# Softmax of a banded attention stage: subtract and row sum on DVE over four heads, one exponential over 1024 columns on ACT

## The chip, the cores and the metric

The program runs on 1 core of a Trainium2 chip. Its time is the device time of one execution in microseconds (us); where several executions are given it is their median. PE is TensorE, DVE is VectorE, ACT is ScalarE, POOL is GpSimd and SP is SyncE, which issues most DMAs.

## What is computed

The kernel is one inference step of a decoder layer. Only its prompt attention matters here: 1024 tokens, 16 query heads of width 64, 4 key/value heads, each block of 128 queries looking at its own 128 keys and the 128 before them. Everything is float32. From the reference:

```python
s = jnp.einsum('...qkgd,...skd->...kgqs', q, k).astype(jnp.float32) * (HEAD_DIM ** -0.5)
s = jnp.where(valid, s, jnp.float32(NEG))
m = jnp.maximum(jnp.max(s, axis=-1), sink)
p = jnp.exp(s - m[..., None])
denom = jnp.sum(p, axis=-1) + jnp.exp(sink - m)
probs = (p / denom[..., None]).astype(v.dtype)
return jnp.einsum('...kgqs,...skd->...qkgd', probs, v)
```

Around it stand a modulation stage before, and attention of the sample tokens, convolution, merge, output projection and a sparse expert layer behind.

## The kernel before, in words

The program is a row of stages, each a block in which every engine has an instruction list written out by hand in order; an engine runs its list strictly in that order and waits on semaphores. The next stage begins when all engines have finished the one before. The change lies in `qkv_attn_stage`, which handles 8 blocks (i = 0 to 7) of 128 tokens as a pipeline. While the attention of block i runs, the query/key/value projection of block i + 2 is done in pieces between its matmuls.

The four heads that share one key/value head form a group g (0 to 3). Their scores are one tile of 128 x 1024: 128 queries by 4 heads x 256 keys. Two tiles S0 and S1 in SBUF take the groups in turn. For each group the work goes round the engines:

- PE `score` (L698) writes the scores to the one PSUM tile psS.
- DVE `soft_group` (L610 to L621) scales and masks them into S, takes the row maxima mx of the four heads, takes the maximum with the sink, forms nm = -mx and ds_ = sink - mx.
- ACT `exp_group` (L416, L418) makes four exponentials of 256 columns, one for each head, each with the head's nm as bias and with its row sum written to rsum; then a small one of ds_ into es.
- DVE `normalise` (L627 to L631) adds rsum and es, takes the reciprocal and multiplies S by it.
- PE `turn_probs` (L666) transposes the tile in eight pieces into the one PSUM tile psT; ACT `move_probs` (L389) copies that to PT; after two groups PE `weigh` (L714) multiplies with the values into psO, and ACT `move_attn` (L425) copies the result out.

The same psT also serves the transposes of the normed input, of the queries and of the keys. The order of the lists in one block is what decides the waits. On DVE it is

```python
soft_group(i, 0)
sum_squares(i + 1, rows1)
soft_group(i, 1)
norm_heads(i + 1, rows1)
normalise(i, 0)
rope(i + 1, rows1, qk if rows1 == P else qk_s)
soft_group(i, 2)
normalise(i, 1)
soft_group(i, 3)
normalise(i, 2)
```

and then `make_h(i + 3)` and `normalise(i, 3)`. PE's list, from the second score on, is score(1), a fill of 4 projection matmuls, turn_probs(0), score(2), a fill of 4, turn_probs(1), a fill of 2, score(3), weigh(0), the transposes of the next block's queries, a fill of 4, turn_probs(2), the transposes of the next keys, a fill of 2, score(0) of the next block, a fill of 2, turn_probs(3), a fill of 4, weigh(1), and the transposes of the input of block i + 3. The profile counts each float32 matmul here twice, so a fill of 4 is x8 there.

Of the kernel before, what the change touches and what calls it, by code (L numbers as in the profile page):

```python
# [18 lines left out]
ALU = mybir.AluOpType  # L19
ACT = mybir.ActivationFunctionType  # L20
# [3 lines left out]
AX = mybir.AxisListType.X  # L24

P = 128
# [8 lines left out]
NH, NKV, HD = 16, 4, 64  # L35
GRP = NH // NKV
# [41 lines left out]
def bc(ap, shape):  # L78

    return ap.to_broadcast(shape)  # L80
# [154 lines left out]
def qkv_attn_stage(nc, d, ident, w_qkv, hT, attnT, qk_s, v_s):  # L235
    with ExitStack() as ctx:
        m = Memory(nc, ctx)
# [22 lines left out]
        S = [m.sb(f"S{b}", [P, GRP, 2 * P]) for b in range(2)]  # L260
        PT = [m.sb(f"PT{b}", [P, GRP, 2, P]) for b in range(2)]
        mx = m.sb("mx", [P, NH])
        nm = m.sb("nm", [P, NH])
        ds_ = m.sb("sink_minus_max", [P, NH])
        es = m.sb("exp_sink", [P, NH])
        rsum = m.sb("rsum", [P, NH])
# [17 lines left out]
        scores, scores_moved, soft_step, max_ready, exps = s("scores"), s("scores_moved"), s("soft_step"), s("max_ready"), s("exps")  # L284
        pv_done, attn_moved, den_step, probs = s("pv_done"), s("attn_moved"), s("den_step"), s("probs")
# [12 lines left out]
        def later(i):  # L298

            return i >= 1  # L300

        def use_h(i):

            return i + 1 if i < 2 else 5 + UT * (i - 2)
# [72 lines left out]
        @block.scalar  # L377
        def _(act):
            act.wait_ge(consts, 3)

            def square_x(i, rows):
                act.wait_ge(x_loaded, 16 * (i + 1))
                if later(i):
                    act.wait_ge(psT_full, use_h(i - 1))
                nc.scalar.activation(h[0:rows, :], x[0:rows, :], ACT.Square, accum_out=ss[0:rows, :]).then_inc(x_squared, 1)

            def move_T(dst, src, use):
                act.wait_ge(psT_full, use)
                nc.scalar.activation(dst, src, ACT.Copy).then_inc(psT_free, 1)  # L389

            def move_h(i, rows):
                if later(i):
                    act.wait_ge(qkv_mult, 3 * i)
                    act.wait_ge(hT_copied, i)
                move_T(hTc[:, :, 0:rows], psT[:, :, 0:rows], use_h(i))

            def move_qkv(i, c, rows):
                act.wait_ge(qkv_mult, 3 * i + c + 1)
                if c == 0 and later(i):
                    act.wait_ge(qkv_read, i)  # L400
                    act.wait_ge(v_kept, i)
                nc.scalar.activation(qkv[0:rows, c * 512:(c + 1) * 512], psQ[c % 2][0:rows, :], ACT.Copy).then_inc(qkv_moved, 1)

            def square_qk(i, rows):
                act.wait_ge(qkv_moved, 3 * (i + 1))
                if later(i):
                    act.wait_ge(roped, i)
                nc.scalar.activation(sq[0:rows, :], qkv[0:rows, 0:QKW], ACT.Square).then_inc(qk_squared, 1)

            def exp_group(i, g):  # L410
                act.wait_ge(max_ready, NKV * i + g + 1)
                if g == 0 and later(i):
                    act.wait_ge(den_step, 2 * NKV * i)
                for j in range(GRP):
                    hd = g * GRP + j
                    nc.scalar.activation(S[g % 2][:, j, :], S[g % 2][:, j, :], ACT.Exp, bias=nm[:, hd:hd + 1],  # L416
                                         accum_out=rsum[:, hd:hd + 1]).then_inc(exps, 1)
                nc.scalar.activation(es[:, g * GRP:(g + 1) * GRP], ds_[:, g * GRP:(g + 1) * GRP], ACT.Exp).then_inc(exps, 1)  # L418

            def move_attn(i, pair):  # L420
                act.wait_ge(pv_done, PAIRS * i + pair + 1)
                for c in range(2):
                    g = 2 * pair + c
                    for par in range(2):
                        nc.scalar.activation(attnT[par * HD:(par + 1) * HD, 2 * g:2 * g + 2, tile_cols(i)],  # L425
                                             psO[pair][c * HD:(c + 1) * HD, 2 * par:2 * par + 2, :], ACT.Copy).then_inc(attn_moved, 1)

            def move_probs(i, g):
                if g >= 2 or later(i):
                    act.wait_ge(pv_done, PAIRS * i + g // 2)  # L430
                move_T(PT[g % 2][:], psT[:, :, :].rearrange("p (j b) q -> p j b q", b=2), use_probs(i, g))

            def move_q(i):
                if i:
                    act.wait_ge(scores, NKV * i)
                move_T(qT[:], psT[:, :, :], use_q(i))

            def move_k(i):
                if i:
                    act.wait_ge(band_shifted, 2 * i - 1)  # L440
                move_T(kband[:, :, 1, :], psT[:, 0:NKV, :], use_k(i))

            for i in range(2):
                square_x(i, P)
                move_h(i, P)
                for c in range(3):
                    move_qkv(i, c, P)
                square_qk(i, P)
            square_x(2, P)
            move_q(0)  # L450
            move_k(0)

            def step(i, rows1, rows2, rows3):
                if rows2:
                    move_h(i + 2, rows2)
                exp_group(i, 0)
                if rows3:
                    square_x(i + 3, rows3)
                exp_group(i, 1)
                move_probs(i, 0)  # L460
                if rows2:
                    move_qkv(i + 2, 0, rows2)
                exp_group(i, 2)
                move_probs(i, 1)
                exp_group(i, 3)
                if rows1 == P:
                    move_q(i + 1)
                move_attn(i, 0)
                if rows2:
                    move_qkv(i + 2, 1, rows2)  # L470
                move_probs(i, 2)
                if rows1 == P:
                    move_k(i + 1)
                move_probs(i, 3)
                if rows2:
                    move_qkv(i + 2, 2, rows2)
                    square_qk(i + 2, rows2)
                move_attn(i, 1)
            steps(step)
# [68 lines left out]
        def _(dve):  # L548
# [51 lines left out]
            def soft_group(i, g):  # L600
                st = Steps(dve, soft_step, base=(NKV * i + g) * 3)
                hs = slice(g * GRP, (g + 1) * GRP)
                which = 1 if later(i) else 0
                sink = sinks[:, hs].rearrange("p (a b) -> p b a", b=2)
                slots = lambda x: x[:, hs].rearrange("p (b a) -> p b a", b=2)
                dve.wait_ge(scores, NKV * i + g + 1)
                if g >= 2 or later(i):

                    dve.wait_ge(psT_full, use_probs(i, g - 2) if g >= 2 else use_probs(i - 1, g + 2))
                nc.vector.scalar_tensor_tensor(S[g % 2][:], psS[:], SCALE, bc(mask[:, which, :].unsqueeze(1), [P, GRP, 2 * P]),  # L610
                                               ALU.mult, ALU.add).then_inc(scores_moved, 1)
                dve.wait_ge(scores_moved, NKV * i + g + 1)
                if g == 0 and later(i):
                    dve.wait_ge(exps, NKV * (GRP + 1) * i)
                st.did(nc.vector.tensor_reduce(mx[:, hs], S[g % 2][:], AX, ALU.max))
                st.wait()
                st.did(nc.vector.tensor_tensor(slots(mx), slots(mx), sink, ALU.max))
                st.wait()
                st.did(nc.vector.tensor_scalar(nm[:, hs], mx[:, hs], -1.0, None, ALU.mult))
                st.wait()  # L620
                nc.vector.tensor_tensor(slots(ds_), sink, slots(mx), ALU.subtract).then_inc(max_ready, 1)  # L621

            def normalise(i, g):
                n = NKV * i + g
                hs = slice(g * GRP, (g + 1) * GRP)
                dve.wait_ge(exps, (GRP + 1) * (n + 1))
                nc.vector.tensor_tensor(den[:, hs], rsum[:, hs], es[:, hs], ALU.add).then_inc(den_step, 1)  # L627
                dve.wait_ge(den_step, 2 * n + 1)
                nc.vector.reciprocal(rden[:, hs], den[:, hs]).then_inc(den_step, 1)
                dve.wait_ge(den_step, 2 * n + 2)  # L630
                nc.vector.tensor_tensor(S[g % 2][:], S[g % 2][:], bc(rden[:, hs].unsqueeze(2), [P, GRP, 2 * P]), ALU.mult).then_inc(probs, 1)  # L631

            make_h(0, P)
# [1480 lines left out]
```

## Time and profile before

| | |
|---|---|
| median of 3 runs | 4255.35 us (4254.72 to 4256.46) |
| the profiled execution's own time | 4252.19 us |
| its span, first to last instruction | 4250.4 us |
| mean granted TensorE clock over the span | 0.854 |
| the attention stage's stretch, 165 to 545 us | 380 us, mean granted clock 0.90 |

The span is one execution seen by the profiler; 1.8 us of its own time lie outside the span. The rows of the trace give the start of a group of instructions in us from the span's start, its busy time, the engine, the line, output and input tiles with their shapes, and in square brackets the idle time of the engine just before, with what ended it. The granted clock is 1.00 at 2.4 GHz and 0.50 at 1.2 GHz.

### The profile page before, as it was taken

What the parts mean: (1) busy time and instruction counts of PE and PEld (TensorE: products, weight loads), DVE (VectorE), ACT (ScalarE), POOL (GpSimd) and SP (SyncE); (2) the same over time, 40 slices, a digit from 0 to 9 for tenths busy, and PEclk for the clock granted to TensorE, in tenths of its full rate; (3) what the DMA queues carried; (4) which work ended last, traced back from release to release, by engine and by line L of the source; (5) the groups of instructions that cost most, each with busy time, mean ns of one, the idle gap of its engine ahead of it and who ended that gap; (6) DMA issues with size and microseconds to landing.
All of it is one profiled execution on the core that took longest, in us unless ns stands there. A gap on an engine that the chain in (4) does not pass through costs nothing.

```text
span 4250.4 us, 45011 instructions
## 1 busy us (share of the span) xinstructions
PE 3071.8 (72%) x16270; PEld 1499.4 (35%) x16270; DVE 2561.1 (60%) x6437; ACT 527.6 (12%) x1589; POOL 1106.6 (26%) x1191
## 2 busy tenths in 40 slices
PE   4787769999998866666666666666666666656665
PEld 1343349999994422222212222122222212111111
DVE  1456642222422677777777777777777777767765
ACT  1244421111200100000000000000000000000000
POOL 0111120000000033333333333333333333333332
PEclk8899859999999988888888888888888888878877
DMA  8000011111236399999999999999999999989998
GB/s 320 28 12 10 4 61 66 61 65 64 92 126 246 120 376 417 416 408 416 413 413 413 415 411 414 418 406 417 412 414 412 413 411 413 410 358 414 414 417 341
DMA packets 203076, 1259.98 MB, mean 296 GB/s; under 512 B 27791, under 2 KB 38655, under 8 KB 65727
## 3 DMA queue, kind: packets, MB, share of 16 engines
q0 software_dynamic: 152064, 1107.36, 63.5%
q1 hardware_dynamic: 50810, 150.04, 10.0%
q8 instruction: 113, 1.85, 0.2%
q14 instruction: 89, 0.73, 0.0%
HBM read 1226.42 MB, written 32.93 MB: 296 GB/s over the span
## 4 chain that ended last, share of the span: by engine, by line
DMA 31%; PE 20%; issue 7%; POOL 5%; DVE 2%; ACT 0%; DVEq 0%; POOLq 0%; ACTq 0%
DMA rows<-in_uv,ids 31%; PE acc_peer L1881 11%; PE ps_h_spread L1869 7%; POOL rows L1819 5%; DVE rows L1924 1%; PE ps_query L1359 1%; DMA h2T_now<-h2T_d 1%; PE ps_scores L1379 0%; DVE dots L1924 0%; PE ps_query L1367 0%; ACT qT_p L1394 0%; DVE x_now L1955 0%; DVE acc_peer L1953 0%; DVEq L1935 0%; DVE pair_scores L1444 0%
## 5 line engine op out<-in xcount | busy, mean ns | idle before, releaser
L1924 DVE CUSTOM_DVE_ANT_0 rows<-rows,ps_h_spread 128x1024 f32<-128x1024 f32 x1056 | 1279.9, 1220 | 661.6 <-DMA rows<-in_uv,ids 339.1
L1819 POOL DMA_INDIRECT rows<-in_uv,ids x1056 | 994.2, 941 | 1755.1 <-PE acc_peer L1881 1484.2
L1869 PE MATMUL ps_h_spread<-h_now,ident 32*128 32x512 f32 x4224 | 737.2, 772 | 892.3 <-DVE dots L1924 892.0
L1881 PE MATMUL acc_peer<-rows,coef_spread 128*32 128x512 f32 x4224 | 778.2, 876 | 2.7 <-DVE coef_spread L1941 2.7
L1869 PEld LDWEIGHTS ps_h_spread<-h_now,ident 32*128 32x128 f32 x4224 | 186.1, 206 | 1218.2 <-DVE dots L1924 1152.4
L1881 PEld LDWEIGHTS acc_peer<-rows,coef_spread 128*32 128x32 f32 x4224 | 144.7, 145 | 615.1 <-issue 506.2
L1359 PE MATMUL ps_query<-wide,h2T_now 128*128 128x256 f32 (+1 forms) x1152 | 318.9, 404 | 25.9 <-DMA h2T_now<-h2T_d 15.4
L975 PE MATMUL conv_bank<-hi_part,w_hi 128*128 128x352 f32 x960 | 310.4, 323 | 3.2 <-DVE w_lo L968 3.2
L975 PE MATMUL conv_bank<-h_lo,w_hi 128*128 128x352 f32 x960 | 308.2, 321 | 0.0
L975 PE MATMUL conv_bank<-hi_part,w_lo 128*128 128x352 f32 x960 | 307.9, 321 | 0.0
L1359 PEld LDWEIGHTS ps_query<-wide,h2T_now 128*128 128x128 f32 (+1 forms) x1152 | 199.1, 189 | 271.6 <-issue 233.8
L686 PE MATMUL psQ<-w_qkv,hTc 128*128 128x512 f32 (+1 forms) x432 | 207.9, 624 | 13.6 <-ACT hTc L389 13.6
L968 DVE TENSOR_TENSOR w_lo<-w_raw,w_hi 128x1024 fp32r<-128x1024 f32 x56 | 68.6, 1225 | 232.3 <-ACT w_hi L964 232.1
L1830 ACT ACTIVATE squares<-dots 128x4 f32<-128x4 f32 x264 | 52.9, 200 | 1154.7 <-DVE dots L1924 1154.6
L975 PEld LDWEIGHTS conv_bank<-hi_part,w_hi 128*128 128x128 f32 x960 | 180.6, 188 | 3.3 <-issue 3.3
L975 PEld LDWEIGHTS conv_bank<-h_lo,w_hi 128*128 128x128 f32 x960 | 180.9, 188 | 0.0
L975 PEld LDWEIGHTS conv_bank<-hi_part,w_lo 128*128 128x128 f32 x960 | 180.3, 188 | 0.0
L1581 PE MATMUL psY<-w_out,mT 128*128 128x512 f32 (+1 forms) x288 | 130.9, 611 | 15.2 <-DMA mT<-merged_d 15.2
L686 PEld LDWEIGHTS psQ<-w_qkv,hTc 128*128 128x128 f32 (+1 forms) x432 | 77.8, 192 | 109.9 <-issue 93.7
L1113 POOL COPY conv_new<-u 128x2 f32 (+1 forms) x8 | 1.5, 187 | 415.9 <-DVE u_s L1144 415.9
L1394 ACT ACTIVATE q_sb<-ps_query 128x256 f32<-128x256 f32 (+1 forms) x72 | 27.4, 381 | 621.7 <-PE ps_query L1359 621.7
L964 ACT ACTIVATE w_hi<-w_raw 128x1024 fp32r<-128x1024 f32 x56 | 59.1, 1056 | 293.0 <-PE conv_bank L975 150.7
(208 smaller groups left out, 3211.5 us busy)
## 6 DMA issues: line engine op xcount, KB each, us to landing
w_raw<-in_w_units SPq DMA_DIRECT2D x56, 512.0 KB, 3.6
rows<-in_uv,ids POOLq DMA_INDIRECT x1056, 11.1
wide<-in_w_ada SPq DMA_DIRECT2D x6, 2048.0 KB, 16.7
w_ada<-in_w_ada SPq DMA_DIRECT2D x6, 2048.0 KB, 17.6
gates_d<-gate_tanh SPq DMA_DIRECT2D x16, 528.0 KB, 2.7
gate<-gates_d SPq DMA_DIRECT2D x16, 528.0 KB, 4.1
w_qkv<-in_w_qkv SPq DMA_DIRECT2D x3, 2048.0 KB, 20.0
merged_d<-merged SPq DMA_DIRECT2D x8, 528.0 KB, 5.5
```

What stands on the lines that cost most here:

```text
L686: mm = nc.tensor.matmul(psQ[c % 2][0:rows, :], hTc[:, k, 0:rows], w_qkv[:, k, c * 512:(c + 1) * 512], start=(k == 0), stop=(k == DK - 1))
L964: nc.scalar.activation(self.hi[q][:], self.raw[q][:], ACT.Copy).then_inc(self.hi_ready, 1)
L968: nc.vector.tensor_tensor(self.lo[q][:], self.raw[q][:], self.hi[q][:].bitcast(F32), ALU.subtract).then_inc(self.lo_ready, 1)
L975: mm = nc.tensor.matmul(out, w[:, k, :], x[:, k, cols], start=(k == 0 and n == 0), stop=(k == DK - 1 and n == 2))
L1359: mm = self.nc.tensor.matmul(self.psq[r, :], self.h2T[:, c, r], self.w[:, c, h * 2 * PHALF:(h + 1) * 2 * PHALF], start=(c == 0), stop=(c = ...
L1394: self.nc.scalar.activation(dst, src, ACT.Copy).then_inc(sem, 1)
L1581: mm = nc.tensor.matmul(psY[b][0:rows, c * 512:(c + 1) * 512], mT[b][:, kk, 0:rows], w[:, kk, c * 512:(c + 1) * 512], start=(kk == 0), sto ...
L1819: nc.gpsimd.indirect_dma_start(ring[r][:], None, d["uv"], bass.IndirectOffsetOnAxis(ap=top.idsT[t % 2][:, n:n + 1], axis=0)).then_inc(land ...
L1830: nc.scalar.activation(sq[q % 2][:], a[q % 2][:], ACT.Square, scale=GELU_B ** 0.5).then_inc(squared, 1)
L1869: mm = nc.tensor.matmul(psB[g % 2][:, c * HALF:(c + 1) * HALF], bc(ident[at:at + NS, col:col + 1], [NS, P]), h2[t % 2][at:at + NS, c * HAL ...
L1881: mm = nc.tensor.matmul(acc[NS * i:NS * i + NS, c * HALF:(c + 1) * HALF], spread[q % 4][:, i, :], ring[(G * q + i) % R][:, D + c * HALF:D ...
L1924: nc.vector.tensor_tensor_reduce(ring[r][:, 0:D], ring[r][:, 0:D], psB[g % 2][:], 1.0, 0.0, ALU.mult, ALU.add, a[q % 2][:, i:i + 1]).then_ ...
```

## The change

`soft_group` no longer makes nm. It subtracts the row maxima from the whole tile S on DVE in one instruction of 128 x 1024, and it is this one that releases ACT. `exp_group` then makes one exponential of the whole tile, without bias and without row sums, and the small one of ds_. `normalise` begins with a reduction of the whole tile on DVE that gives the row sums. The counts that the semaphores wait for change with the number of instructions. Nothing is moved to another place in a list.

```diff
--- before.py
+++ after.py
@@ -260,7 +260,6 @@
         S = [m.sb(f"S{b}", [P, GRP, 2 * P]) for b in range(2)]
         PT = [m.sb(f"PT{b}", [P, GRP, 2, P]) for b in range(2)]
         mx = m.sb("mx", [P, NH])
-        nm = m.sb("nm", [P, NH])
         ds_ = m.sb("sink_minus_max", [P, NH])
         es = m.sb("exp_sink", [P, NH])
         rsum = m.sb("rsum", [P, NH])
@@ -410,11 +409,8 @@
             def exp_group(i, g):
                 act.wait_ge(max_ready, NKV * i + g + 1)
                 if g == 0 and later(i):
-                    act.wait_ge(den_step, 2 * NKV * i)
-                for j in range(GRP):
-                    hd = g * GRP + j
-                    nc.scalar.activation(S[g % 2][:, j, :], S[g % 2][:, j, :], ACT.Exp, bias=nm[:, hd:hd + 1],
-                                         accum_out=rsum[:, hd:hd + 1]).then_inc(exps, 1)
+                    act.wait_ge(den_step, 3 * NKV * i)
+                nc.scalar.activation(S[g % 2][:], S[g % 2][:], ACT.Exp).then_inc(exps, 1)
                 nc.scalar.activation(es[:, g * GRP:(g + 1) * GRP], ds_[:, g * GRP:(g + 1) * GRP], ACT.Exp).then_inc(exps, 1)
 
             def move_attn(i, pair):
@@ -611,23 +607,25 @@
                                                ALU.mult, ALU.add).then_inc(scores_moved, 1)
                 dve.wait_ge(scores_moved, NKV * i + g + 1)
                 if g == 0 and later(i):
-                    dve.wait_ge(exps, NKV * (GRP + 1) * i)
+                    dve.wait_ge(exps, NKV * 2 * i)
                 st.did(nc.vector.tensor_reduce(mx[:, hs], S[g % 2][:], AX, ALU.max))
                 st.wait()
                 st.did(nc.vector.tensor_tensor(slots(mx), slots(mx), sink, ALU.max))
                 st.wait()
-                st.did(nc.vector.tensor_scalar(nm[:, hs], mx[:, hs], -1.0, None, ALU.mult))
+                st.did(nc.vector.tensor_tensor(slots(ds_), sink, slots(mx), ALU.subtract))
                 st.wait()
-                nc.vector.tensor_tensor(slots(ds_), sink, slots(mx), ALU.subtract).then_inc(max_ready, 1)
+                nc.vector.tensor_tensor(S[g % 2][:], S[g % 2][:], bc(mx[:, hs].unsqueeze(2), [P, GRP, 2 * P]), ALU.subtract).then_inc(max_ready, 1)
 
             def normalise(i, g):
                 n = NKV * i + g
                 hs = slice(g * GRP, (g + 1) * GRP)
-                dve.wait_ge(exps, (GRP + 1) * (n + 1))
+                dve.wait_ge(exps, 2 * (n + 1))
+                nc.vector.tensor_reduce(rsum[:, hs], S[g % 2][:], AX, ALU.add).then_inc(den_step, 1)
+                dve.wait_ge(den_step, 3 * n + 1)
                 nc.vector.tensor_tensor(den[:, hs], rsum[:, hs], es[:, hs], ALU.add).then_inc(den_step, 1)
-                dve.wait_ge(den_step, 2 * n + 1)
+                dve.wait_ge(den_step, 3 * n + 2)
                 nc.vector.reciprocal(rden[:, hs], den[:, hs]).then_inc(den_step, 1)
-                dve.wait_ge(den_step, 2 * n + 2)
+                dve.wait_ge(den_step, 3 * n + 3)
                 nc.vector.tensor_tensor(S[g % 2][:], S[g % 2][:], bc(rden[:, hs].unsqueeze(2), [P, GRP, 2 * P]), ALU.mult).then_inc(probs, 1)
 
             make_h(0, P)
```

On DVE, from the second group's scores (S1) to the normalised first group (S0) in block 0, the list before is as follows (qkv, sq and rsh belong to the next block's head norm).

```order
L610 SCALAR_TENSOR_TENSOR S1<-psS,mask 128x1024
L615 TENSOR_REDUCE mx<-S1 128x4
L617 TENSOR_TENSOR mx<-mx,sinks 128x4
L619 TENSOR_SCALAR nm<-mx 128x4
L621 TENSOR_TENSOR sink_minus_max<-sinks,mx 128x4
L572 TENSOR_TENSOR sq<-qkv,rsh 128x1280
L574 TENSOR_TENSOR sq<-sq,gain 128x1280
L627 TENSOR_TENSOR den<-rsum,exp_sink 128x4
L629 RECIPROCAL rden<-den 128x4
L631 TENSOR_TENSOR S0<-S0,rden 128x1024
```

The same piece of DVE's list with the change:

```order
L606 SCALAR_TENSOR_TENSOR S1<-psS,mask 128x1024
L611 TENSOR_REDUCE mx<-S1 128x4
L613 TENSOR_TENSOR mx<-mx,sinks 128x4
L615 TENSOR_TENSOR sink_minus_max<-sinks,mx 128x4
L617 TENSOR_TENSOR S1<-S1,mx 128x1024
L568 TENSOR_TENSOR sq<-qkv,rsh 128x1280
L570 TENSOR_TENSOR sq<-sq,gain 128x1280
L623 TENSOR_REDUCE rsum<-S0 128x4
L625 TENSOR_TENSOR den<-rsum,exp_sink 128x4
L627 RECIPROCAL rden<-den 128x4
L629 TENSOR_TENSOR S0<-S0,rden 128x1024
```

The small TENSOR_SCALAR is gone, a TENSOR_TENSOR over 1024 columns stands behind the small ones of the first half, and a TENSOR_REDUCE over 1024 columns stands ahead of the three instructions of the second half. All else keeps its place.

On ACT, the exponentials of the first two groups of a block, with the square of a later block's input (h, ss) between them, stand so before:

```order
L416 ACTIVATE S0,rsum<-S0,nm 128x256 x4
L418 ACTIVATE exp_sink<-sink_minus_max 128x4
L385 ACTIVATE h,ss<-x 128x1024
L416 ACTIVATE S1,rsum<-S1,nm 128x256 x4
L418 ACTIVATE exp_sink<-sink_minus_max 128x4
L389 ACTIVATE PT0<-psT 128x1024
L402 ACTIVATE qkv<-psQ0 128x512
L416 ACTIVATE S0,rsum<-S0,nm 128x256 x4
```

and so with the change:

```order
L413 ACTIVATE S0<-S0 128x1024
L414 ACTIVATE exp_sink<-sink_minus_max 128x4
L384 ACTIVATE h,ss<-x 128x1024
L413 ACTIVATE S1<-S1 128x1024
L414 ACTIVATE exp_sink<-sink_minus_max 128x4
L388 ACTIVATE PT0<-psT 128x1024
L401 ACTIVATE qkv<-psQ0 128x512
L413 ACTIVATE S0<-S0 128x1024
```

Each x4 has become one instruction that neither reads nm nor writes rsum; the order is the same. PE's, POOL's and SP's lists are unchanged.

## Rows read from the trace of the kernel before

**Rows 1.** Windows view: busy us (count) of PE, PEld, DVE, ACT, POOL; clock, DMA share, GB/s.

```profile
165.00:545.00 380.00, 292.47 (x1135) 141.98 (x1136) 231.17 (x333) 171.00 (x449) 57.25 (x68) 0.90 0.04 11
```

**Rows 2.** Who waited for whom from 165 to 545 us: total, times, longest.

```profile
DVE S L610 <- PE psS L698: 91.8, 23, 5.9
...
PE psT L666 <- DVE S L631: 54.5, 17, 9.0
...
DVE den L627 <- ACT exp_sink L418: 1.4, 2, 0.7
```

**Rows 3.** Groups by line and form, 100 to 600 us: busy us, mean ns.

```profile
L416 ACT ACTIVATE S<-S,nm 128x256 f32<-128x256 f32 x128 | 63.4, 497 | 73.1 <-DVE sink_minus_max L621 73.0
...
L631 DVE TENSOR_TENSOR S<-S,rden 128x1024 f32<-128x1024 f32 x32 | 39.2, 1224 | 1.1
...
L416 ACT ACTIVATION_READ_ACCUMULATOR S<-S,nm 128x1 f32 x128 | 24.0, 187 | 0.0
...
L385 ACT ACTIVATE h<-x 128x1024 f32<-128x1024 f32 x7 | 7.3, 1042 | 0.0
```

**Rows 4.** Timeline of DVE, block 3, from its second group's scores.

```profile
319.44 1.23 DVE L610 SCALAR_TENSOR_TENSOR S<-psS,mask 128x1024 f32<-128x1024 f32 x1 [4.25 <-PE psS L698]
320.70 1.22 DVE L615 TENSOR_REDUCE mx<-S 128x4 f32<-128x1024 f32 x1
321.95 0.16 DVE L617 TENSOR_TENSOR mx<-mx,sinks 128x4 f32<-128x4 f32 x1
322.15 0.17 DVE L619 TENSOR_SCALAR nm<-mx 128x4 f32<-128x4 f32 x1
322.35 0.16 DVE L621 TENSOR_TENSOR sink_minus_max<-sinks,mx 128x4 f32<-128x4 f32 x1
322.43 1.49 DVE L572 TENSOR_TENSOR sq<-qkv,rsh 128x1280 f32<-128x1280 f32 x1
...
335.15 1.22 DVE L631 TENSOR_TENSOR S<-S,rden 128x1024 f32<-128x1024 f32 x1
```

**Rows 5.** Timeline of PE in the same block.

```profile
327.04 1.97 PE L666 MATMUL psT<-ident,S 128*128 128x128 f32 x8 [4.02 <-DVE S L631]
328.94 2.08 PE L698 MATMUL psS<-kband,qT 64*128 64x256 f32 x8
330.95 4.49 PE L686 MATMUL psQ<-w_qkv,hTc 128*128 128x512 f32 x8
336.43 1.10 PE L666 MATMUL psT<-ident,S 128*128 128x128 f32 x8 [0.99 <-DVE S L631]
337.37 1.88 PE L686 MATMUL psQ<-w_qkv,hTc 128*128 128x512 f32 x4
339.18 1.14 PE L698 MATMUL psS<-kband,qT 64*128 64x256 f32 x8
...
346.69 1.06 PE L666 MATMUL psT<-ident,S 128*128 128x128 f32 x8
```

**Rows 6.** Timeline of ACT, the same block's last exponentials and third PT copy.

```profile
343.47 0.51 ACT L416 ACTIVATE S<-S,nm 128x256 f32<-128x256 f32 x1 [4.82 <-DVE sink_minus_max L621]
...
348.54 1.02 ACT L389 ACTIVATE PT<-psT 128x1024 f32<-128x1024 f32 x1
```

**Rows 7.** Windows view behind the 4 us wait of rows 5, same columns.

```profile
326.00:332.00 6.00, 4.96 (x18) 3.29 (x19) 5.93 (x7) 1.02 (x1) 0.00 (x0) 0.50 0.01 3
332.00:334.00 2.00, 2.00 (x6) 0.89 (x5) 1.97 (x2) 0.24 (x1) 0.00 (x0) 0.86 0.00 0
```

**Rows 8.** Timeline of PE in block 4: the same two waits.

```profile
376.29 1.40 PE L666 MATMUL psT<-ident,S 128*128 128x128 f32 x8 [4.03 <-DVE S L631]
...
385.68 1.10 PE L666 MATMUL psT<-ident,S 128*128 128x128 f32 x8 [2.01 <-DVE S L631]
```

**Rows 9.** Timeline of PE in block 7: the third turn_probs.

```profile
533.13 1.09 PE L666 MATMUL psT<-ident,S 128*128 128x128 f32 x8 [1.78 <-DVE S L631]
```

**Rows 10.** Timeline of DVE in block 7: the head norm.

```profile
510.82 1.48 DVE L572 TENSOR_TENSOR sq<-qkv,rsh 32x1280 f32<-32x1280 f32 x1 [0.95 <-POOL rsh L505]
```

## The prediction

> **What bounds the kernel now.** I read the windows first, for how much the stage with the change weighs and how full its engines are: 380 us of a span of 4250.4, PE busy 292, DVE 231, ACT 171 at a mean clock of 0.90 [rows 1]. No engine is full, so the waits decide. The list of waits has two rows that face each other: DVE waits 91.8 us for PE's scores, and PE waits 54.5 us for DVE's normalised tile, while DVE waits for the exponentials 1.4 us in all [rows 2]. PE and DVE take turns at being late, ACT is hardly ever waited for. So I went to the timelines, to see in which part of a block each turn falls.
>
> In block 3 (the other full blocks look alike) the reader should follow this chain. DVE takes up group 1's scores at 319.44, after a wait for PE, and from there runs without a gap through soft_group(1), the head norm, normalise(0), rope, soft_group(2) and normalise(1), whose multiplication begins at 335.15 [rows 4]. PE waits for it twice: 4.02 us until turn_probs(0) at 327.04 and 0.99 us until turn_probs(1) at 336.43 [rows 5]. Then comes PE's turn: fill, score(3) at 339.18 and the rest up to turn_probs(2) at 346.69, which begins without idle time, and the third PT copy on ACT at 348.54, behind which PE's last wait of the block ends [rows 5, 6]. The block's time is thus a DVE part, from score(1) to turn_probs(1), and a PE and ACT part.
>
> **The change, part by part.**
>
> *The subtraction.* It reads and writes the tile as the multiplication by rden does, with the same kind of broadcast, and that takes 1224 ns on average [rows 3]. It waits for ds_ as ds_ waited for nm, so in the small instructions ds_ takes nm's place, at 0.20 us behind mx [rows 4]. Until DVE's next instruction soft_group takes 322.43 - 319.44 = 2.99 us now. With the change: 1.26 + 1.25 to the small ones, 0.20 to ds_, 0.20 to the subtraction, and 1.14 until the next starts (a 1.22 us instruction with the 0.08 us overlap of the last two small rows' kind) = 4.05. That is +1.06 us a group.
>
> *The row sum.* A reduction of 1024 columns, like that for the maximum, whose next instruction starts 321.95 - 320.70 = 1.25 us behind it [rows 4]. normalise becomes longer by 1.25 us. The trace has no sum of this tile; below nothing is excluded, and the other end is the 1.49 us of DVE's 1280 column instruction [rows 4], so at most +0.24.
>
> *ACT.* Four exponentials of 497 ns, each overlapping the next, and four reads of an accumulator of 187 ns [rows 3] become one of 1024 columns. The trace has no exponential of this size; the square of 128 x 1024 takes 1042 ns [rows 3], and the other end is four times 497, or 1988. I take 1.04, from the nearer operation. That ends a group some 1.0 us earlier. It is worth next to nothing, since DVE waits for ACT 1.4 us in the whole stage [rows 2]; it only cancels the later start where an exponential stands ahead of other ACT work, see below. In sum 32 x 2.31 = 74 us are added to DVE and some 33 taken from ACT.
>
> *Which of it lies on the chain.* Of group 0's subtraction nothing: DVE then waits for ACT's square and for PE anyway (the 4.25 us wait at 319.44 [rows 4]). In the DVE part stand soft_group(1), normalise(0), soft_group(2) and normalise(1): 2 x 1.06 + 2 x 1.25 = +4.62 us until turn_probs(1). PE can't take that up, because its score(2) and its fills lie inside the stretch: they moved +2.31 with turn_probs(0).
>
> In the PE and ACT part, soft_group(3) and normalise(2) bring group 2's tile 2.31 later relative to score(3). Now its multiplication ends some 1.7 us before turn_probs(2) begins (the same 4.6 us behind the start of soft_group(3), which follows score(3) by about 1.2: 339.18 + 1.2 + 4.6 = 345.0 against 346.69 [rows 5]). So turn_probs(2) slips by about 0.65. ACT's third PT copy at 348.54 stands behind other ACT work, not behind PE: turn_probs(2) ends at 347.75, 0.79 earlier [rows 5, 6]. That ACT work begins with the exponentials at 343.47 [rows 6], now +1.06 later and 1.03 shorter. Net +0.04. normalise(3) has several us until its turn_probs. Cover gone, each would cost what it is long, 1.25 and 1.06. So a block costs 4.66 us, and seven such blocks (0 to 6) 32.6 us.
>
> *Block 7* has no fills, and from its scores on DVE and PE simply alternate. Its first +1.06 falls mostly into DVE's 0.95 us wait for POOL ahead of the head norm [rows 10]; then 1.3 until turn_probs(0), +2.3 until turn_probs(1), +2.3 until turn_probs(2) (at 533.13 now [rows 9]), and the last tile comes at +5.5 in place of +8.2, because ACT's chain of copies had covered the rest: 5.5 us.
>
> *TensorE's clock.* This is the cost that the diff doesn't show. After the 4.02 us wait the clock is at 0.50, that is 1.2 GHz, from 326 to 332, and back at 2.4 GHz in the course of 332 to 334 [rows 7]: turn_probs(0) takes 1.97 against 1.10, score(2) 2.08 against 1.14 [rows 5]. It costs nothing now, since DVE is what PE waits for next. After the 0.99 us wait and, in block 4, the 2.01 us wait, the clock stays up: turn_probs(1) takes 1.10 there too [rows 5, 8]. With the change turn_probs(1) follows turn_probs(0) after 9.39 + 2.31 = 11.70 us. PE's work between fills 8.4 us in block 3 (to 335.44 [rows 5]) and 7.4 in block 4 (376.29 to 383.67 [rows 8]). The second wait becomes 3.3 to 4.3 us, nearer to the 4.02 that took the clock down than to the 2.01 that did not. And behind this wait the chain is PE's own: turn_probs(1), fill, score(3), 3.9 us at full clock. Bounds per block: nothing (as behind 2.01 us) and 3.6 (1.90 + 3.6 + 2.08 at the low clock for 0.94 + 1.81 + 1.14). A low stretch behind a 4 us wait reaches 5.5 us into the work in block 3 [rows 5, 7] and less in block 4, where turn_probs(0) took 1.40 [rows 8]; half of it is lost, so 1.5 to 2.7. I take 2.0 us: 14 us in seven blocks. In block 7, turn_probs(2) and (3), now at 1.09 us [rows 9], would stand behind longer waits: 1.1 us more in the chain.
>
> The Trainium skill, TensorE: Matmul & The Clock Gate, section HAM oscillation, tells of a kernel whose wait came back with every tile and took the clock down every single time. By that rule the loss comes in all seven blocks, as in my sum; the trace agrees for the 4.02 us waits, and no row shows it for the new ones.
>
> **Sum.** 32.6 + 5.5 + 14 + 1.1 = 53.2 us. Against the profiled execution's own 4252.2 that is 4305.4; the median of the runs shown is 3.1 us above that execution, so 4308.5, and I say 4308. Behind the stage everything starts at a barrier and is only shifted.
>
> **Rivals.**
>
> *The clock holds* (20%). The second waits are too short or fall badly for a change of level. Then only the DVE chain remains: 32.6 + 5.5 = 38.1, giving 4293. For it: 2.01 us did nothing in block 4. Against: the new wait is at least 3.3.
>
> *The clock takes everything* (15%). Each second burst up to score(3) runs at 1.2 GHz, 3.6 us a block: 38.1 + 25 + 2 = 65.1, giving 4320. For it: 5.5 us of work ran at the low level in block 3. Against: block 4's shorter stretch.
>
> *Not slower* (3%). DVE has 91.8 us of waits for PE [rows 2], more than the 74 us added. If the added work fell into these, the end would stay, and ACT's 1.0 us in eight blocks ahead of the query copy could even give 8 us: 4247. It decides from where DVE's tile is ready 4.6 us before PE asks for turn_probs(1). The rows say PE waits there, 0.99 and 2.01 us [rows 5, 8].
>
> The Trainium skill, Perfetto Trace Analysis, section Optimizing Scalar/DVE Operations, says that grouping into larger operations can improve throughput if the engine is saturated. By that rule ACT's 33 us would count only if ACT were the bound, near 4222; with ACT busy 171 us of 380 [rows 1] the trace gives it no weight beyond this 3%.
>
> *The middle case, as forecast*: 62%.
>
> **The numbers.** 4308 is the middle case. The lower end is the case in which the clock holds, less its spread of some 4 us (half of the ACT and row sum unknowns, and the clock in block 7): 4289. The upper end is the case of full loss: 4320. Left out are the 3% and some spread above, about 1 in 10. About 0.2%, 8.5 us, is what a measurement of this kernel can tell from no change. Faster 0.02, within 0.01, slower 0.97: the added chain alone is four times that bound.
>
> **What the profile of the changed kernel would show.** Right: the subtraction at 1.22 us and the sum at 1.22, 32 times each; the exponential of 1024 near 1.04; PE's wait before turn_probs(0) 6.3 us in place of 4.0 and before turn_probs(1) 3 to 4; DVE's total wait for PE's scores lower; the stage's stretch some 50 us longer and the rest as long as before; the mean clock of the stage below 0.90, with a second low stretch in each block that covers score(3). Wrong: score(3) at 1.14 us in most blocks would say that the clock holds; a subtraction well above 1.22 would mean that POOL or the PSUM reader disturbs it; PE's wait before turn_probs(1) still near 1 us would mean that the added work was hidden.

## The result and the profile after

| | before | with the change |
|---|---|---|
| median | 4255.03 us (4 runs) | 4304.57 us (4303.52 to 4305.47, 4 runs) |
| ratio | | 1.0118, 95% interval 1.0100 to 1.0135 |
| span of the profiled execution | 4250.4 us | 4301.7 us |

The change makes the kernel 49.5 us slower. Forecast were 53, that is 4308 us, in a range of 4289 to 4320. The page of the profile after, its first line and that of PE:

```profile
span 4301.7 us, 44819 instructions
...
PE 3081.7 (72%) x16270; PEld 1509.3 (35%) x16270; DVE 2632.3 (61%) x6469; ACT 496.6 (12%) x1365; POOL 1108.4 (26%) x1191
```

The span has grown by 51.3 us. Where, is read from the windows. This is the attention stage, which now ends some 50 us later (columns as in rows 1):

```profile
165.00:595.00 430.00, 305.57 (x1120) 148.78 (x1121) 303.36 (x365) 138.04 (x225) 56.16 (x68) 0.85 0.03 9
```

Against [rows 1] the stretch is 50 us longer, DVE has 72 us more work in it, ACT 33 less, and the mean clock went from 0.90 to 0.85. To leave the edges out, I take for each kernel the time from the first transpose of an input block in this stage (psT<-ident,h behind the first scores) to the first matmul of the next stage (psA), and call it the stage's length: 374.5 us before (169.79 to 544.26), 425.7 after (169.29 to 595.01). That is 51.2 more. From its end to the end of the span it is 3706 and 3707 us.

The waits of the changed kernel in the stage (total, times, longest), and the groups of the new instructions:

```profile
PE psT L664 <- DVE S L629: 97.5, 24, 10.3
DVE S L606 <- PE psS L696: 79.0, 23, 6.6
```

```profile
L617 DVE TENSOR_TENSOR S<-S,mx 128x1024 f32<-128x1024 f32 x32 | 39.2, 1225 | 1.1
...
L623 DVE TENSOR_REDUCE rsum<-S 128x4 f32<-128x1024 f32 x32 | 38.7, 1211 | 0.0
...
L413 ACT ACTIVATE S<-S 128x1024 f32<-128x1024 f32 x32 | 33.8, 1055 | 116.7 <-DVE S L617 116.7
```

PE's waits for DVE's tile went from 54.5 to 97.5 us, DVE's for PE's scores from 91.8 to 79.0 [rows 2]. So DVE's waits for PE took up only 12.8 of its 72 us of new work, and PE's waits for DVE grew by 43.0. Subtraction and sum cost 1.225 and 1.211 us, as expected from the rows of their kind; the exponential of 1024 columns 1.055.

Now PE's timeline in block 2, the piece that [rows 5] show for block 3 (in block 2 the two waits before were 4.03 and 1.09 us):

```profile
294.95 1.97 PE L664 MATMUL psT<-ident,S 128*128 128x128 f32 x8 [6.33 <-DVE S L629]
296.85 1.77 PE L696 MATMUL psS<-kband,qT 64*128 64x256 f32 x8
298.55 3.70 PE L684 MATMUL psQ<-w_qkv,hTc 128*128 128x512 f32 x8
306.65 1.97 PE L664 MATMUL psT<-ident,S 128*128 128x128 f32 x8 [4.40 <-DVE S L629]
308.42 3.58 PE L684 MATMUL psQ<-w_qkv,hTc 128*128 128x512 f32 x4
311.93 1.13 PE L696 MATMUL psS<-kband,qT 64*128 64x256 f32 x8
...
320.10 1.09 PE L664 MATMUL psT<-ident,S 128*128 128x128 f32 x8 [0.70 <-DVE S L629]
322.50 0.63 PE L664 MATMUL psT<-ident,qk_k_twice 128*128 128x128 f32 x4 [1.30 <-ACT PT L388]
```

The reader should see four things. The wait before turn_probs(0) is 6.33 us, for 4.02. The wait before turn_probs(1) is 4.40, for 0.99. From turn_probs(1) to score(3) it takes 5.28 us, for 2.75. And turn_probs(2) and the keys' transposes stand behind short waits of 0.70 and 1.30. The windows over the second wait show why the third number grew:

```profile
298.00:304.00 6.00, 4.25 (x14) 1.64 (x10) 5.86 (x8) 0.81 (x3) 0.00 (x0) 0.98 0.01 3
305.00:306.00 1.00, 0.00 (x0) 0.00 (x0) 0.93 (x3) 0.00 (x0) 0.00 (x0) 0.50 0.00 0
306.00:312.00 6.00, 5.35 (x14) 2.85 (x14) 0.60 (x1) 1.02 (x1) 0.00 (x0) 0.51 0.01 1
312.00:314.00 2.00, 2.00 (x14) 1.05 (x16) 0.89 (x1) 0.00 (x0) 0.61 (x1) 1.00 0.00 0
```

The clock is at 2.4 GHz while PE finishes its fill, falls to 1.2 in the wait and is back only as score(3) begins. Blocks 3 and 6 look the same. In blocks 0, 1 and 5 the waits are 3.10 to 3.44 us and the clock falls only behind them, in turn_probs(1) or, as here in block 1, in the fill, which takes 3.48 us for 1.88:

```profile
252.74 1.10 PE L664 MATMUL psT<-ident,S 128*128 128x128 f32 x8 [3.10 <-DVE S L629]
253.67 3.48 PE L684 MATMUL psQ<-w_qkv,hTc 128*128 128x512 f32 x4
```

In block 4 the wait is 2.89 us, and the clock stays up:

```profile
416.15 1.10 PE L664 MATMUL psT<-ident,S 128*128 128x128 f32 x8 [2.89 <-DVE S L629]
417.09 1.88 PE L684 MATMUL psQ<-w_qkv,hTc 128*128 128x512 f32 x4
```

### The profile page after: what moved, and what is told of

Same layout as the page of the kernel before. It is cut to its first block, busy times and chain, and to the rows that moved or that the text cites. A ratio compares the mean times of both kernels' runs of the same rounds, so it can differ in the third digit from the quotient of the medians.

```text
span 4301.7 us, 44819 instructions
## 1 busy us (share of the span) xinstructions
PE 3081.7 (72%) x16270; PEld 1509.3 (35%) x16270; DVE 2632.3 (61%) x6469; ACT 496.6 (12%) x1365; POOL 1108.4 (26%) x1191
## 4 chain that ended last, share of the span: by engine, by line
DMA 28%; PE 21%; issue 7%; POOL 4%; DVE 3%; ACT 0%; DVEq 0%; POOLq 0%; ACTq 0%
DMA rows<-in_uv,ids 28%; PE acc_peer L1879 12%; PE ps_h_spread L1867 7%; POOL rows L1817 4%; DVE rows L1922 2%; PE ps_query L1357 1%; DMA h2T_now<-h2T_d 1%; PE ps_scores L1377 0%; DVE dots L1922 0%; PE ps_query L1365 0%; ACT qT_p L1392 0%; DVE acc_peer L1951 0%; DVE x_now L1953 0%; DVE picked L1479 0%; DVE half_gates L1487 0%
## 5 line engine op out<-in xcount | busy, mean ns | idle before, releaser
L1867 PE MATMUL ps_h_spread<-h_now,ident 32*128 32x512 f32 x4224 | 725.9, 761 | 896.4 <-DVE dots L1922 893.7
L684 PE MATMUL psQ<-w_qkv,hTc 128*128 128x512 f32 (+1 forms) x432 | 216.8, 647 | 13.6 <-ACT hTc L388 13.6
L664 PE MATMUL psT<-ident,S 128*128 128x128 f32 x256 | 47.9, 349 | 98.7 <-DVE S L629 97.5
```

Of the source, the lines that this page charges most:

```text
L664: mm = nc.tensor.transpose(psT[0:width, j, 0:rows], src, ident[0:rows, 0:rows])
L684: mm = nc.tensor.matmul(psQ[c % 2][0:rows, :], hTc[:, k, 0:rows], w_qkv[:, k, c * 512:(c + 1) * 512], start=(k == 0), stop=(k == DK - 1))
L1867: mm = nc.tensor.matmul(psB[g % 2][:, c * HALF:(c + 1) * HALF], bc(ident[at:at + NS, col:col + 1], [NS, P]), h2[t % 2][at:at + NS, c * HAL ...
```

## The experiments

In the table, the stage's length is of each kernel's profiled execution, taken as above; the time is the median of all its executions, the ratio is to the kernel before on the same chip. What lies behind the stage is untouched in all of them, but took 3705 to 3713 us in the profiled executions (3711 in keep_chain, after_busy and before_fill3, 3713 in after_fill3). So differences of a few microseconds are read from the stage's length. One of keep_hidden's ten executions took 7135.2 us, for which the record has no reason; it is not in the ratio, and the other nine took 4254.0 to 4258.4.

| kernel | time, us | ratio (95%) | stage's length, us |
|---|---|---|---|
| before | 4255 | | 374.5 |
| changed | 4304.6 | 1.0118 (1.0100 to 1.0135) | 425.7 |
| sub_only | 4284.3 | 1.0067 (1.0050 to 1.0084) | 405.1 |
| sum_only | 4281.3 | 1.0061 (1.0044 to 1.0078) | 402.5 |
| wide_only | 4246.5 | 0.9977 (0.9966 to 0.9989) | 366.4 |
| keep_hidden | 4257.5 | 1.0002 (0.9992 to 1.0012) | 377.2 |
| keep_chain | 4300.6 | 1.0108 (1.0091 to 1.0125) | 417.2 |
| after_busy | 4297.8 | 1.0097 (1.0080 to 1.0113) | 418.9 |
| before_fill | 4253.2 | 0.9996 (0.9986 to 1.0005) | 376.0 |
| after_fill | 4290.2 | 1.0085 (1.0068 to 1.0102) | 409.0 |
| before_fill2 | 4253.4 | 1.0001 (0.9991 to 1.0011) | 373.3 |
| after_fill2 | 4283.4 | 1.0076 (1.0059 to 1.0093) | 403.5 |
| before_fill3 | 4239.2 | 0.9965 (0.9952 to 0.9977) | 359.7 |
| after_fill3 | 4273.7 | 1.0046 (1.0033 to 1.0059) | 396.1 |

**The three parts apart.** The edits are shortened: the kernels choose these lines group by group. In sub_only DVE subtracts and ACT keeps four exponentials with row sums (against the changed kernel):

```diff
-nc.scalar.activation(S[g % 2][:], S[g % 2][:], ACT.Exp).then_inc(exps, 1)
+for j in range(GRP):
+    hd = g * GRP + j
+    nc.scalar.activation(S[g % 2][:, j, :], S[g % 2][:, j, :], ACT.Exp, accum_out=rsum[:, hd:hd + 1]).then_inc(exps, 1)
...
-nc.vector.tensor_reduce(rsum[:, hs], S[g % 2][:], AX, ALU.add).then_inc(den_step, 1)
```

> One part alone: the subtraction on DVE in all groups, but four exponentials of 256 columns, without bias and with their row sums, and no reduction in normalise. Theory: 2 x 1.06 us a block on DVE's chain, and 0.7 to 1.06 more because the last exponentials start 1.06 later with nothing saved on ACT; the wait before turn_probs(1) becomes 2.0 to 3.1 us, so the clock falls behind some of them (about 5 us in all); block 7 about 2: 4283, between 4276 and 4292. Rival (the subtraction is covered): 4256.

sum_only is the kernel before with the row sum taken from ACT to DVE:

```diff
-nc.scalar.activation(S[g % 2][:, j, :], S[g % 2][:, j, :], ACT.Exp, bias=nm[:, hd:hd + 1], accum_out=rsum[:, hd:hd + 1]).then_inc(exps, 1)
+nc.scalar.activation(S[g % 2][:, j, :], S[g % 2][:, j, :], ACT.Exp, bias=nm[:, hd:hd + 1]).then_inc(exps, 1)
...
+nc.vector.tensor_reduce(rsum[:, hs], S[g % 2][:], AX, ALU.add).then_inc(den_step, 1)
```

> The other part alone: the row sum as a reduction on DVE in all groups, exponentials of 256 columns with bias nm but without row sums. Theory: 2 x 1.25 us a block on DVE's chain, up to 0.36 given back by shorter exponentials; wait before turn_probs(1) 2.2 to 3.3 us, clock about 5 us; block 7 about 4: 4279, between 4271 and 4288. If both parts add up, this and the subtraction alone are together some 50 us above before. Rival (covered): 4256.

wide_only has ACT's part alone. It leaves out the subtraction and the row sums, so it gives a price and no softmax:

```diff
+nc.scalar.activation(S[g % 2][:], S[g % 2][:], ACT.Exp, scale=0.05).then_inc(exps, 1)
...
+nc.vector.tensor_tensor(den[:, hs], es[:, hs], half[:, hs], ALU.subtract).then_inc(den_step, 1)
```

> ACT's part of the change alone: one exponential of 1024 columns a group without bias, no subtraction and no row sums anywhere (left out; the scores are scaled by 0.05, the denominator is made of the sink term). 33 us less ACT work, and 0.2 us less on DVE a group for the missing nm. Theory: ACT is hardly on the chain. 0.4 us a block from DVE, and about 0.7 a block because the copy of the next queries and with it the third PT copy come earlier until they wait for turn_probs(2): 7 x 1.1 + 2 = 10 us less than before, 4245, between 4240 and 4251. Rival (ACT's work is the bound, grouping pays in full): 4222. Rival (worth nothing): 4252 to 4255.

Measured 4284.3, 4281.3 and 4246.5; all three fell where the chain theory had them, and the three covered or bound rivals (4256, 4256, 4222) are out. In stage lengths the parts are +30.6, +28.0 and -8.0 us: together +50.6, against 51.2 for the change. That they meet so closely is partly luck. From turn_probs(1) to score(3), where a low clock costs time, the seven blocks lose 8.1 us to it in sub_only and 10.6 in sum_only, but 12.5 and not 18.7 in the changed kernel. And nm is gone from DVE's list both in sub_only and in wide_only. So not all of the 8.0 us of wide_only are ACT's: a block without a low stretch behind its keys or input takes 46.27 us for 47.60, 1.33 less, and 0.40 of that is DVE's (score(1) to turn_probs(1) 17.78 for 18.18, block 4). ACT's saved work is worth the other 0.9 us a block, some 6.5 of 33 us in seven blocks (an estimate from these rows).

**The same work on and off the chain.** In both kernels the exponentials are the wide ones, and half of DVE's 64 new instructions are left out, so these too give prices and no softmax. The groups that keep the subtraction (SUB) and the sum (SUM):

```diff
-SUB, SUM = (0, 1, 2, 3), (0, 1, 2, 3)   # changed kernel
+SUB, SUM = (1, 2), (0, 1)               # keep_chain
+SUB, SUM = (0, 3), (2, 3)               # keep_hidden
```

> The changed kernel with half of DVE's added work left out: the subtraction stays for groups 1 and 2 and the row sum for groups 0 and 1, those that I put on the chain; the other four are left out (scores unsubtracted and scaled by 0.05 in groups 0 and 3, no row sums in groups 2 and 3), so 37 us of DVE work less. Theory (only what lies between score(1) and turn_probs(1) counts): a block loses at most 0.8 us, since the exponentials of group 3 start 1.3 us earlier and ACT's third PT copy then waits for turn_probs(2) instead; block 7 loses some 3: 4296, between 4292 and 4302. Rival (DVE's total work counts): half of the 49.5 us is given back, 4280.

> The other half left out: the subtraction stays for groups 0 and 3 and the row sum for groups 2 and 3, those that I called covered; groups 1 and 2 are not subtracted (scaled by 0.05) and groups 0 and 1 have no row sums. DVE has 37 us less work than in the changed kernel and 36 more than before. Theory: the time of before. soft_group(1) and (2) are 0.2 us shorter than before each, 0.4 x 7 = 2.8 us less, block 7 some 2.7 more, and no second low stretch of the clock: 4255, between 4250 and 4260. Rival (DVE's total work counts): 4280.

Measured 4300.6 and 4257.5. With equal DVE work the one is at 1.0108 and the other at 1.0002. This is the sharpest result of the study: what an instruction costs is decided by its place in the list. keep_chain came 4.6 us above my number and inside the range. But the time of before isn't the price of nothing: both kernels also have ACT's saving and no nm. Against wide_only, which has none of the 32 instructions, the ones on the chain cost 50.7 us of stage and the others 10.8. A block of keep_hidden without a low stretch takes 47.23 us for 46.27, and turn_probs(2) stands behind 0.70 us of wait for none. The added work off the chain takes back what ACT had given. Who waited in keep_hidden, from 165 to 545 us (lines are shifted; L622 is the first instruction of soft_group):

```profile
DVE S L622 <- PE psS L722: 68.5, 23, 4.2
PE psT L690 <- DVE S L655: 60.5, 24, 9.0
```

PE waits for DVE 60.5 us, near the 54.5 of before and far from the 97.5 of the changed kernel, while DVE's waits for PE fell from 91.8 to 68.5: these waits took up 23.3 us of the 39 that the 32 instructions are busy.

**The clock, with the DVE chain untouched.** after_busy puts work into PE's second wait that nobody uses:

```diff
 def turn_probs(i, g):
+    if g == 1 and i < NT - 1:
+        pe.wait_ge(psT_free, use_probs(i, g) - 1)
+        for _ in range(3):
+            nc.tensor.matmul(psT[:, 0:4, :], ident[:], w_qkv[:, 0, 0:512], start=True, stop=True)
     pe.wait_ge(probs, NKV * i + g + 1)
```

> The changed kernel, with three float32 matmuls of 512 columns into the unused psT ahead of PE's wait for turn_probs(1), in blocks 0 to 6. They take 2.8 us at full clock and lie inside that wait, which is 2.9 to 4.5 us now. Theory (the low clock behind this wait costs time): the clock stays at 1.00 there, turn_probs(1) to score(3) takes 2.75 us in every block in place of 4.3 to 5.4, 12.4 us less in all: 4292, between 4290 and 4296. Rival (the DVE chain alone makes the loss, and the slow matmuls are covered): 4304 or above.

PE in block 2, the unused matmuls, turn_probs(1) and score(3):

```profile
298.25 2.74 PE L729 MATMUL psT<-w_qkv,ident 128*128 128x512 f32 x6
301.82 1.10 PE L690 MATMUL psT<-ident,S 128*128 128x128 f32 x8 [0.83 <-DVE S L655]
...
304.57 1.13 PE L722 MATMUL psS<-kband,qT 64*128 64x256 f32 x8
```

turn_probs(1) to score(3) takes 2.74 or 2.75 us in blocks 0 to 5, and 2.85 in block 6 as before: the low stretches behind this wait are gone, as the theory says, and the stage became 6.8 us shorter where the rival had nothing. But 12.4 were expected, and 4297.8 us lies above the range of 4290 to 4296. The rest came back in other places. In block 1 of this run the clock is low behind the 1.71 us wait for the transposed input:

```profile
223.22 3.27 PE L710 MATMUL psQ<-w_qkv,hTc 128*128 128x512 f32 x4 [1.71 <-ACT hTc L397]
226.42 1.49 PE L722 MATMUL psS<-kband,qT 64*128 64x256 f32 x8
```

1.98 us of fill have become 3.27, and score(1) comes 1.28 us later after the transposes than in the changed kernel (6.00 for 4.72). Of the six block lengths in this run (from one turn_probs(1) to the next: 53.90, 52.24, 53.91, 52.25, 53.94 and 53.06), three are 1.65 to 1.69 us above the 52.25 of a block without such a stretch. The last holds one too: its length without is 51.5, the changed kernel's 53.22 less its 1.70 behind turn_probs(1). That makes 6.5 in all. Three of the four stretches stand behind the wait for the transposed input (1.71 or 1.48 us), one behind the 1.30 us wait ahead of the keys. Why the clock falls behind these short waits in this kernel and not in the changed one is not settled by it.

**Moving PE's fill.** Three pairs of kernels move two projection matmuls in PE's list, in the kernel before and in the changed one. before_fill and after_fill:

```diff
 score(i, 1)
-fill(2)
+fill(3)
 turn_probs(i, 0)
 score(i, 2)
 fill(2)
 turn_probs(i, 1)
-fill(1)
 score(i, 3)
```

> The kernel before, with PE's fill of 2 projection matmuls between turn_probs(1) and score(3) moved up, into the fill ahead of turn_probs(0), where PE waits 4.0 us. Theory (a block is a DVE part and then a PE part, and only PE work behind turn_probs(1) counts there): each of seven blocks loses the fill's 1.81 us, 4242.5, between 4240 and 4246. Rival (DVE is the bound throughout): 4255.

> The changed kernel with the same move of the fill. Theory: 1.81 us a block less, 12.7, and the low stretch behind turn_probs(1) meets less work of the chain, some 3 us less: 4289, between 4283 and 4293. If the loss of the change is the chain's as worked out, it stays 38 us and more above the kernel before with the same move.

after_fill came at 4290.2, as expected. before_fill did not: 4253.2 for a range of 4240 to 4246, no difference that can be told. Its PE in block 1, from turn_probs(0):

```profile
231.55 1.09 PE L690 MATMUL psT<-ident,S 128*128 128x128 f32 x8 [2.31 <-DVE S L655]
232.57 1.13 PE L722 MATMUL psS<-kband,qT 64*128 64x256 f32 x8
233.63 3.70 PE L710 MATMUL psQ<-w_qkv,hTc 128*128 128x512 f32 x8
240.94 1.97 PE L690 MATMUL psT<-ident,S 128*128 128x128 f32 x8 [3.61 <-DVE S L655]
242.84 2.08 PE L722 MATMUL psS<-kband,qT 64*128 64x256 f32 x8
```

The fill has gone from the chain, and the first wait is 2.31 us, after which the clock stays up: turn_probs(0) takes 1.09 where it took 1.97. Just for that the fill in front of the second wait is done sooner, and the second wait has grown from 1.18 to 3.61 us. Behind this one the clock is low, in front of score(3): 1.97 and 2.08 for 1.10 and 1.14 [rows 5]. From turn_probs(1) to turn_probs(2) it takes 11.16 us for 10.26, though 1.81 us of fill are gone from there: the clock took 2.7. The wait ahead of the next keys gave 0.7 back (1.26 for 1.95), and so the move is worth nothing. The time from turn_probs(0) to turn_probs(1) is DVE's, 9.39 us in both kernels, so PE's work that ends sooner there means a longer second wait. In before, the slow matmuls behind the first wait had been useful: they filled the second.

So the fill was put ahead of the second wait, in before_fill2 and after_fill2:

```diff
 score(i, 2)
-fill(2)
+fill(3)
 turn_probs(i, 1)
-fill(1)
 score(i, 3)
```

> The kernel before with the same fill moved to another place: behind score(2), ahead of PE's second wait, not ahead of the first. Theory (the clock decides between the places): the first wait stays 4.0 us, its low stretch stays in front of a wait, and the second wait shrinks to nothing instead of growing to 3.6 as in before_fill; the clock stays up behind turn_probs(1), which then reaches score(3) in 1.0 us in place of 2.75. turn_probs(1) itself comes up to 0.8 us later where the slow fills overrun. 0.9 to 1.7 us a block: 4247, between 4242 and 4250. Rival (the clock had no part in before_fill, moving the fill gains nothing): 4255.

> The changed kernel with that move. Theory: the second wait falls from 2.9 to 4.5 us to 1.1 to 2.7, mostly short enough that the clock stays up, and turn_probs(1) reaches score(3) in 1.0 us: 3.5 us a block less than the changed kernel, 24 in all, 4280, between 4276 and 4288. Rival (only the moved work counts): 12.7 less, 4292.

after_fill2, 4283.4: 21 us faster than the changed kernel, and below what the moved work alone explains (4292). before_fill2, 4253.4 for a range of 4242 to 4250: again nothing. Its PE in block 1, from the second fill:

```profile
235.93 5.93 PE L710 MATMUL psQ<-w_qkv,hTc 128*128 128x512 f32 x12
241.70 1.04 PE L690 MATMUL psT<-ident,S 128*128 128x128 f32 x8
242.67 1.13 PE L722 MATMUL psS<-kband,qT 64*128 64x256 f32 x8
...
253.20 0.63 PE L690 MATMUL psT<-ident,qk_k_twice 128*128 128x128 f32 x4 [1.95 <-ACT PT L397]
253.66 3.21 PE L710 MATMUL psQ<-w_qkv,hTc 128*128 128x512 f32 x4
256.80 1.45 PE L722 MATMUL psS<-kband,qT 64*128 64x256 f32 x8
```

The second wait is gone and the clock is up there: turn_probs(1) to score(3) in 0.97 us. But behind the 1.95 us wait for a PT copy, ahead of the next keys, the fill takes 3.21 us for 1.88 and score(0) 1.45 for 1.13. In the kernel before this happened in one block of seven, block 3:

```profile
349.70 1.09 PE L666 MATMUL psT<-ident,qk_k_twice 128*128 128x128 f32 x4 [1.95 <-ACT PT L389]
350.58 3.11 PE L686 MATMUL psQ<-w_qkv,hTc 128*128 128x512 f32 x4
```

Here it happens in blocks 0 to 5, and from one turn_probs(1) to the next the first five take 47.75 to 47.78 us, with it.

before_fill3 and after_fill3 move one more fill, into that wait:

```diff
 turn_probs(i, 2)
+fill(1)
 if rows1 == P:
     turn_k(i + 1)
-fill(1)
 if rows1 == P:
     score(i + 1, 0)
```

> before_fill2 with a second move: the fill of 2 matmuls that stands behind the transposes of the next keys goes ahead of them, into the 1.95 us in which PE waits there for ACT's PT copy, and behind which the clock fell in every block of before_fill2. Theory (before_fill2's gain of 0.93 us a block was eaten by this low stretch of 1.65): with the wait filled the clock stays up there, the 0.93 shows, and score(0) of the next block, now behind the kband copy alone, comes some 0.9 earlier: 1.8 us a block, 4242, between 4238 and 4247. Rival (the stage's time is set by something that no fill moves): 4253.

> The changed kernel with both moves. The wait ahead of the keys is only 1.3 us there, so the fill overruns it by 0.5 and score(0) gains about 0.4 to 0.9 a block; two low stretches of 1.65 us that after_fill2 still has may go: 4278, between 4273 and 4284. What the change costs on these lists is then still some 35 us.

before_fill3, 4239.2: 14 us faster than before, interval 0.9952 to 0.9977, the fastest kernel of the study that does all of the work. Its PE in block 1, turn_probs(1) with score(3), and then the fill, the keys and score(0):

```profile
240.23 1.10 PE L690 MATMUL psT<-ident,S 128*128 128x128 f32 x8 [0.29 <-DVE S L655]
241.26 1.13 PE L722 MATMUL psS<-kband,qT 64*128 64x256 f32 x8
...
249.67 1.88 PE L710 MATMUL psQ<-w_qkv,hTc 128*128 128x512 f32 x4
251.79 0.63 PE L690 MATMUL psT<-ident,qk_k_twice 128*128 128x128 f32 x4 [0.23 <-ACT PT L397]
253.25 1.13 PE L722 MATMUL psS<-kband,qT 64*128 64x256 f32 x8 [0.84 <-ACT kband L397]
```

No wait is above 0.84 us in these rows and no stretch is low; its six block lengths, from one turn_probs(1) to the next, are 45.07, 46.08, 45.02, 45.07, 47.08 and 44.58 us, for 47.6 before (46.88 the last). The 47.08 has a low stretch behind a 1.71 us wait for the transposed input. after_fill3 is at 4273.7. On these lists the change costs 36.3 us of stage (396.06 against 359.73), near the chain's 38.1 alone, and turn_probs(1) to score(3) takes 1.02 or 1.03 us in every block of after_fill3 but the last: the part that the clock adds is gone there.

## Why the prediction was right, step by step

*The DVE chain, 4.66 us a block.* Right. Block 4 has no second low stretch in either kernel (turn_probs(1) to score(3) 2.75 in both), and from its turn_probs(1) to the next it grew from 47.60 to 52.25: 4.65.

*What is covered.* Right for the change as a whole, shown by keep_hidden. From score(3) to turn_probs(2) it takes 8.17 us in block 2 for the 7.51 of [rows 5], 0.66 more where 0.65 were forecast, and the wait ahead of the keys shrank from 1.95 to 1.30 instead of passing it on.

*ACT.* Right that it only cancels the later start of group 3's exponentials: sub_only, without the saving, has a block without a low stretch of 50.40 us, 2.80 more than before, where the two subtractions on the chain are 2.12. Without the added DVE work the saving is worth some 0.9 us a block (wide_only).

*The clock, 2.0 us a block.* The size was near, 12.5 us in seven blocks for the forecast 14, and the mechanism too: it fell in or behind six of the seven second waits, which were 2.89 to 4.49 us long (forecast 3.3 to 4.3). One detail was wrong. I had the low stretch cover score(3), as the bound of 3.6 us did. In all six it was over when score(3) began or just after (1.13 to 1.18 us), so that turn_probs(1) and the fill paid, 1.6 to 2.5 us. Score(3) at 1.14 us was to be the sign that the clock holds; it was the wrong place to look. The bound's own terms add up to 3.69 us and not 3.6, which would put the case of full loss at 4321. That block 4's nothing and the 1.6 to 2.5 us of the other six come near 7 x 2.0 together is partly luck, since nothing in the prediction told them apart.

*Block 7.* Forecast 6.6; its last weigh (L712) began 50.75 us later than before (589.39 for 538.64), its score(1) 44.03 (549.28 for 505.25): 6.7. The steps are +1.27 until turn_probs(0), +2.31 and +2.30 until turn_probs(1) and (2), nothing until (3), and +0.87 until that weigh, behind a turn_probs(3) of 1.94 us for 1.06.

*What the sum did not have.* Block 0's first fill is slow (3.38 us), 1.4 us more until score(1) than before; block 3 of before, which the prediction took as like the others, had a low stretch behind its keys of 1.6 that the changed kernel doesn't have. They cancel. 7 x 4.66 + 12.5 + 6.7 + 1.4 - 1.6 = 51.6, for 51.2 measured in the stage.

The rule of the Trainium skill, TensorE: Matmul & The Clock Gate, section HAM oscillation — how this bites in real kernels, that a wait which comes back with every tile costs a low stretch every time, held for the 4 and 6.3 us waits and in six of seven second ones; behind block 4's 2.89 us wait no low stretch came. The rule of the Trainium skill, Perfetto Trace Analysis, section Optimizing Scalar/DVE Operations, that grouping helps a saturated engine, promised nothing here: ACT was not saturated, and wide_only's stage is 8.0 us shorter with 33 us less ACT work.

## What to carry to other kernels

Before work goes from one engine to another, find out for every instance who waits for whom right behind it: 32 instructions of the same two kinds cost 43 us more at one place of the list than at another. Ask too what the cover is worth by itself: the ones off the chain looked free only because ACT's saving paid for them. If PE stands in the chain behind a wait, count with the wait's length also the slow matmuls behind it, and look whether a fill can be put into exactly that wait. A move of fills is only judged when all of PE's waits are looked at together, since a clock that stays up behind one wait can make the next longer (before_fill).

## What the runs showed of the hardware that I had not expected

The clock also fell behind waits of 1.3 to 1.95 us. Behind the 1.95 us wait ahead of the keys it fell in one block of seven before, and in blocks 0 to 5 of before_fill2, where the list around it was the same and only a fill 12 us earlier had moved. In keep_hidden it fell behind a 1.30 us wait there in blocks 2 and 5:

```profile
300.27 1.09 PE L690 MATMUL psT<-ident,qk_k_twice 128*128 128x128 f32 x4 [1.30 <-ACT PT L397]
301.15 3.10 PE L710 MATMUL psQ<-w_qkv,hTc 128*128 128x512 f32 x4
```

It stayed up behind a wait of 2.89 us in the changed kernel and behind 2.31 to 2.40 us in blocks 1 to 6 of before_fill. So the wait's length alone doesn't decide. A change at one place can switch a loss of 1.65 us on or off at another, and in before_fill2 it did so in six blocks alike. What decides it, no run here shows.
